# One decoder step: finished rows move into the turned rows' buffer, four diagonal tiles in place of eight, eight query-weight tiles in place of six

**Profiler page.** One profiled execution on the slowest core, in us unless ns is written; L12 is line 12 of the kernel. 1 busy time (PEld: TensorE's weight loads), 2 busy tenths in 40 slices (PEclk: granted clock), 3 DMA queues, 4 the chain that ended last, 5 costly groups with the idle time before them and its releaser, 6 DMA issues.

```text
span 3534.0 us, 52997 instructions
## 1 busy us (share of the span) xinstructions
PE 3216.1 (91%) x17651; PEld 1704.5 (48%) x17651; DVE 2408.4 (68%) x5831; ACT 826.9 (23%) x2031; POOL 2116.3 (60%) x2229
## 2 busy tenths in 40 slices
PE   4998998699999989999999999989999999989877
PEld 2665665454545454445444544454445444534422
DVE  5464324767766776677667766776677677877785
ACT  2322101122122212321222122222222222221211
POOL 0011900466667666776676667666776676676664
PEclk9999999899999999999999999999999999999999
DMA  4345132799999999999999999999999999999997
GB/s 161 101 125 144 47 111 77 278 365 387 409 408 408 405 409 399 403 396 409 396 402 396 408 402 399 397 409 402 398 399 409 405 394 389 409 408 399 393 382 301
DMA packets 388701, 1213.88 MB, mean 343 GB/s; under 512 B 50066, under 2 KB 97558, under 8 KB 388304
## 3 DMA queue, kind: packets, MB, share of 16 engines
q0 software_dynamic: 302112, 1099.09, 79.6%
q1 hardware_dynamic: 84592, 109.24, 9.1%
q10 hardware_dynamic: 1728, 2.16, 0.2%
HBM read 1186.83 MB, written 31.94 MB: 345 GB/s over the span
## 4 chain that ended last, share of the span: by engine, by line
PE 50%; DMA 19%; DVE 9%; issue 6%; POOL 5%; SPq 0%; DVEq 0%; ACT 0%; POOLq 0%
PE ep_ps L1413 32%; DMA rings<-in_peer_v_dram,idx 14%; PE front_ps L1282 8%; DMA rings<-in_peer_u_dram,idx 5%; PE front_ps L1333 4%; POOL rings L733 2%; DVE rings L1785 2%; PE front_ps L1351 2%; PE ep_ps L321 2%; POOL w_o L1203 2%; POOL w_o L1210 1%; PE front_ps L1433 0%; PE front_ps L1342 0%; PE ep_ps L1418 0%; DVE top_places L1698 0%
## 5 line engine op out<-in xcount | busy, mean ns | idle before, releaser
L1413 PE MATMUL ep_ps<-rings,diag 128*128 128x512 f32 x4096 | 2005.9, 617 | 162.5 <-DMA rings<-in_peer_v_dram,idx 141.1
L733 POOL DMA_INDIRECT rings<-in_peer_u_dram,idx x1024 | 980.7, 958 | 666.3 <-issue 394.6
L1785 DVE CUSTOM_DVE_ANT_0 rings<-rings,x_ps 128x1024 f32<-128x1024 f32 x1024 | 1238.7, 1212 | 98.0 <-DMA rings<-in_peer_u_dram,idx 94.6
L733 POOL DMA_INDIRECT rings<-in_peer_v_dram,idx x1024 | 988.5, 965 | 403.5 <-issue 258.2
L1413 PEld LDWEIGHTS ep_ps<-rings,diag 128*128 128x128 f32 x4096 | 722.8, 193 | 939.9 <-issue 609.6
L1527 ACT ACTIVATE diag<-ident,act_v 128x128 f32<-128x128 f32 x1024 | 352.4, 390 | 123.1 <-PE ep_ps L1413 66.1
L1351 PEld LDWEIGHTS front_ps<-h1T,wq_ring 128*128 128x128 f32 x2304 | 288.9, 198 | 64.9 <-issue 64.9
L1351 PE MATMUL front_ps<-h1T,wq_ring 128*128 128x128 f32 (+1 forms) x2304 | 288.9, 279 | 1.2 <-issue 1.2
L1507 ACT ACTIVATE q_T<-front_ps 128x128 f32<-128x128 f32 (+1 forms) x144 | 38.3, 266 | 777.6 <-PE front_ps L1351 777.6
L491 PE MATMUL job_ps<-rings,w_ring 128*128 128x352 f32 (+2 forms) x672 | 209.0, 474 | 7.8 <-ACTq L535 3.9
L321 PE MATMUL ep_ps<-rings 128*128 128x352 f32 x576 | 198.9, 481 | 2.1 <-DMA rings<-in_w_in_dram 2.1
(11 more groups left out here) (348 smaller groups left out, 2984.8 us busy)
## 6 DMA issues: line engine op xcount, KB each, us to landing
wq_ring<-scratch_wq_tiles SPq DMA_DIRECT2D x96, 512.0 KB, 6.9
rings<-in_peer_u_dram,idx POOLq DMA_INDIRECT x1024
rings<-in_peer_v_dram,idx POOLq DMA_INDIRECT x1024
ops<-scratch_op_blocks SPq DMA_DIRECT2D x35, 256.0 KB, 8.9
scratch_wq_tiles<-in_w_q_dram SPq DMA_DIRECT2D x16, 512.0 KB, 5.2
w_ring<-in_w_in_dram SPq DMA_DIRECT2D x12, 512.0 KB, 4.0
rings<-in_w_in_dram SPq DMA_DIRECT2D x12, 512.0 KB, 7.5
xrow<-in_x_prompt_dram SPq DMA_DIRECT2D x8, 512.0 KB, 3.7
```

Of the source, the lines that this page charges most:

```text
L733: return pool.indirect_dma_start(out=ring, out_offset=None, in_=table, in_offset=bass.IndirectOffsetOnAxis(ap=index, axis=0))
L1413: mm = pe.matmul(out_ps[:, half, :], diag[:, s % RING, :], v[:, s % RING, half * 512:(half + 1) * 512], start=head == 0 and s == 0, stop=h ...
L1785: dve.tensor_tensor_reduce(u[:, s % RING, :], u[:, s % RING, :], x, 1.0, 0.0, ALU.mult, ALU.add, hu[:, par, s:s + 1]).then_inc(dots, 1)
```

**Starting point.**

| | us |
|---|---|
| three runs without profile | 3535.76, 3536.49, 3540.34; median 3536.49 |
| the profiled execution, its own time | 3535.68 |
| its span, first to last instruction | 3534.0 |
| PE busy with matmuls | 3216.1 (91%) |
| DVE busy | 2408.4 (68%) |
| POOL busy | 2116.3 (60%) |
| ACT busy | 826.9 (23%) |
| DMA bytes | 1213.88 MB, mean 343 GB/s |

**Reference program.**

```python
q = (xt @ w_q).reshape(T, 8, 2, 128)                  # 8 heads, two halves of 128
sc = einsum('thpd,hpnd->thpn', q, sub_keys)           # 128 keys per half
s_top, i_top = top_k(sc, 16)
cand = s_top[:, :, 0, :, None] + s_top[:, :, 1, None, :]   # 16 x 16 pair sums
best, pos = top_k(cand, 16)                           # 16 experts of 16,384 per head
...
hu  = einsum('tkd,td->tk', peer_u[idx], xt)           # one row of 1,024 per token and expert
act = gelu(hu) * softmax(best)
out = einsum('tk,tkd->td', act, peer_v[idx])
h2  = layer_norm(ALPHA * h1 + out)
```

**Patch.** Seven tiles get another place or size. The tile of finished rows `y_rows` goes away: `y` is now the memory of `h1T`, and ACT, before it writes `h1T` of block nb, waits for the store of block nb-2's rows. `diag` has 4 tiles (`DIAGS`) in place of 8; ACT waits for four more sums before each diagonal. `sums2` is the same memory as `sums`, so that the replacement of the first eight maxima runs in place. The ring `w_q` has NW = 8 tiles in place of 6: of the 16 tiles of a block the first eight are those that the block before used last, and eight are loaded. The samples' small vectors move from `diag` into the ring's last tile, `z_rows` into the time mix's `rk`, for which DVE gets one wait before the first step of block 1, and `samp_expert` into `ops`.

```diff
 def pick_tiles(nc, ctx, name):
-    k.sums2 = ctx.enter_context(nc.sbuf_tensor(name + "_sums2", [P, TOPK, TOPK], F32))
+    k.sums2 = k.sums
...
         DIAG_LEAD = 2
+        DIAGS = 4
...
-        NW = 6
+        NW = 8
...
-        diag = sb("diag", [P, RING, P])
+        diag = sb("diag", [P, DIAGS, P])
...
-        alpha_eye, y = sb("alpha_eye", [P, P]), sb("y_rows", [P, D])
+        alpha_eye = sb("alpha_eye", [P, P])
...
         h, h1T = sb("h_block", [P, D]), sb("h1T", [P, KT, P])
+        y = flat(h1T)
...
-        samp_rows, samp_vecs, samp_sa = diag[0:R, 0:2, :], per_head(diag[0:BH, 2:5, :]), diag[0:BH, 5, 0:HD]
-        samp_o, z_rows = sb("samp_o", [BH, 2, HD]), y[0:NS + 2, 0:CONVW]
+        samp_room = w_q[:, NW - 1]
+        samp_rows, samp_vecs, samp_sa = samp_room[0:R, 0:2, :], per_head(samp_room[0:BH, 2:5, :]), samp_room[0:BH, 5, 0:HD]
+        samp_o, z_rows = sb("samp_o", [BH, 2, HD]), flat(rk)[0:NS + 2, :]
...
-        samp_expert = sb("samp_expert", [NS, H, TOPK], U32)
+        samp_expert = ops[0:NS, 1, 3, :].rearrange("p (h k) -> p h k", h=H).bitcast(U32)
...
-                            mm = pe.matmul(out_ps[:, half, :], diag[:, s % RING, :], v[:, s % RING, half * 512:(half + 1) * 512],
+                            mm = pe.matmul(out_ps[:, half, :], diag[:, s % DIAGS, :], v[:, s % RING, half * 512:(half + 1) * 512],
...
                 elif f == H1T_AT:
+                    if nb >= 2:
+                        act.wait_ge(y_stored, 16 * (nb - 1))
                     act.wait_ge(front_pe.sem, front_pe.value(nb, "turned"))
...
                 def diagonal(s):
-                    act.wait_ge(v_used, (turn - 1) * TOPK + s + 1)
+                    act.wait_ge(v_used, (turn - 1) * TOPK + s + 1 + RING - DIAGS)
                     gate = act_v[:, 1 - par, s:s + 1] if s < TOPK else act_v[:, par, s - TOPK:s - TOPK + 1]
-                    act.activation(diag[:, s % RING, :], t.ident[:, :], ACT.Copy, scale=gate).then_inc(diag_ready, 1)
+                    act.activation(diag[:, s % DIAGS, :], t.ident[:, :], ACT.Copy, scale=gate).then_inc(diag_ready, 1)
...
             def front_slot(nb, f):
                 rows = rows_of(nb)
+                if (nb, f) == (1, 0):
+                    dve.wait_ge(samp_stored, 80)
```

More of the change, by code:

```diff
@@ L1432, in a_turn @@
                         for half in range(2):
-                            mm = pe.matmul(wide_ps[0:NS, half, :], diag[:, e, 0:NS], v[:, e, half * 512:(half + 1) * 512],
+                            mm = pe.matmul(wide_ps[0:NS, half, :], diag[:, e % DIAGS, 0:NS], v[:, e, half * 512:(half + 1) * 512],
                                            start=e == 0, stop=e == EACH - 1)
@@ L1558, in a_turn @@
                     for e in range(EACH):
-                        act.wait_ge(v_used, turn * TOPK + e + 1)
-                        act.activation(diag[:, e, 0:NS], by_token[:, :], ACT.Copy, scale=samp_hu[:, e:e + 1]).then_inc(diag_ready, 1)
+                        act.wait_ge(v_used, turn * TOPK + e + 1 + RING - DIAGS)
+                        act.activation(diag[:, e % DIAGS, 0:NS], by_token[:, :], ACT.Copy, scale=samp_hu[:, e:e + 1]).then_inc(diag_ready, 1)
             def finish(b):
```

**Effect.** The edit saved 0.6% of the run time.

The changed kernel takes 3516.39 us (median of 4 runs, 3514.34 to 3518.52) against 3536.73 us for the kernel before (4 runs, 3535.76 to 3540.34): ratio 0.994, 95% interval 0.9927 to 0.9952. That is 20.3 us less; forecast were 20.6 us less and 3516 us.

The account below looks back on a forecast made before the run. The DMA engines were taken to bound the blocks, setting when the next block's products start. 3535.68 - 20.6 = 3515.1, all other terms 0; with the median 0.8 above the profiled run, 3516 us, range 3510 to 3530.

Parts of the forecast that it names:

- The query ring: Query tile loads: 16 fewer at 1.285 us each, 2.57 us per pass, 20.6 us in all; full gain given 68%.
- The limit of about 358 GB/s: HBM limit per core from the skill; the prediction used the trace's 408 GB/s instead, 20.6 us rather than 23.4.
- the waits at the end of turn 7: PE's 4.3 to 5.2 us for `peer_v` before each new block; 2.57 us comes out of them, leaving 2 or 3.
- Four diagonals: Diagonals ACT builds for PE's sums: cost 0, at most 67 us; the rival that they stall DVE had 8%.
- the signs named: Next profile: ACT's diagonals wait more often for PE's sums (L1413), DVE's wait before the gates (L1829) stays unchanged.
- 4.6 us to spare at a turn's end: End of turn 19: sum 13 ended at 1516.08, DVE's last dot product at 1520.71, so the Gelu would not delay DVE.
- The other edits at 0: One pair-sum tile, finished rows in `h1T`, samples' rows: each cost 0; uncovered at most 0.3, 46 and 6.6 us.
- The start at 0: Two loads move from the second burst into the first: cost nothing, bounds 2 x 1.285 us lost or gained.
- Half given back: Rival, 10%: the loads' stretch shortens but the hole at the change of the block's rows grows, half the gain lost, 3526 us.

Follow-up runs that it names:

- experiment 1: The changed kernel with the query ring back at six tiles (96 loads), other edits kept: 3536.82 us, ratio 0.9998 to the kernel before.
- 2: The changed kernel with a query ring of seven tiles (88 loads): 3528.09 us, ratio 0.997 to the kernel before.
- 5: The changed kernel with a query ring of four tiles (112 loads): 3558.82 us, ratio 1.0053 to the kernel before.
- 7: The changed kernel with a query ring of nine tiles (72 loads), room made by sharing other tiles: 3509.35 us, ratio 0.9915 to the kernel before.
- 8: The changed kernel with four query tiles loaded per later pass instead of eight (48 loads), output partly wrong: 3475.74 us, ratio 0.9824 to the kernel before.
- 9: The changed kernel with no query tile loaded after the first pass (16 loads), output partly wrong: 3434.19 us, ratio 0.9707 to the kernel before.
- experiment 6: The changed kernel with two diagonal tiles instead of four: 3527.21 us, ratio 0.9969 to the kernel before.
- experiment 4: The changed kernel with the first burst's eight tiles each loaded three times, 16 more loads in the start: 3518.02 us, ratio 0.9946 to the kernel before.

**Why the prediction was right, and where not.**

**The query ring** was priced rightly: 16 loads by 1.285 us, 20.6 us, against 20.3 measured. Per block it was 2.62 us on average in the profile for 2.57 forecast. Experiments 1, 2, 5, 7, 8 and 9 put rings and loads from 112 down to 16 on one line: against the kernel before on the same chip each of them but the first, which removes no load, gives 1.19 to 1.32 us per load, and the 1.283 us from experiment 1 to 9 is 524,288 bytes at 409 GB/s, the rate that the windows show. The limit of about 358 GB/s that the Trainium skill states in "DMA: Bandwidth & Descriptors", section Specifications, doesn't hold for this core, as the prediction said. The Trainium skill's page "Perfetto Trace Analysis", section Engine Utilization, says of a core that runs alone that it can go beyond that share, to about 120%. 409 / 358 = 114% agrees; what the other core of the pair did, no row here shows.

**The step that failed** is the reading of the waits at the end of turn 7. The prediction took their 4.3 to 5.2 us as the reserve out of which the 2.57 us would be paid, and expected 2 or 3 us to be left. In block 2 they stayed at 5.2 us with eight loads, and at 5.3 us with none. The timeline after the change shows what they are:

```profile
1697.11 1.98 PE L1416 MATMUL ep_ps<-rings,diag 128*128 128x512 f32 x4 [0.57 <-DMA rings<-in_peer_v_dram,idx]
1699.68 1.98 PE L1416 MATMUL ep_ps<-rings,diag 128*128 128x512 f32 x4 [0.59 <-DMA rings<-in_peer_v_dram,idx]
1701.60 0.68 PE L1285 MATMUL front_ps<-ops 64*64 64x64 f32 x16
```

The sums start 2.57 us apart, and two gathers of 524,288 bytes at 409 GB/s take 2.56 us. The 0.57 us before each is the difference between the pace of the transfers and PE's work for a slot, as in the earlier trace rows. Of the eight waits that make the 5.2 us six are of this kind; one is 0.25 and one 1.54 us, and with no loads these two are 0.26 and 1.54. Bytes taken away earlier bring the gathers and the sums forward together, and the difference stays. The forecast came out right because the step needed only that PE waits there, and it does; the reserve itself lies elsewhere. In the queries' stretch PE's sums waited 8.4 us for `peer_v` before and 7.2 after, 0.2 with no later loads:

```profile
L1413 PE MATMUL ep_ps<-rings,diag 128*128 128x512 f32 x154 | 76.2, 621 | 8.5 <-DMA rings<-in_peer_v_dram,idx 8.4
```

```profile
L1416 PE MATMUL ep_ps<-rings,diag 128*128 128x512 f32 x154 | 74.6, 609 | 7.2 <-DMA rings<-in_peer_v_dram,idx 7.2
```

The reserve was also larger than these waits: the same 440 matmuls took PE 103.69 us before and 97.59 with no loads (the last section comes back to it). So in this block 112.2 - 97.6 = 14.6 us of it were there, and not 5.

The Trainium skill, "Perfetto Trace Analysis", section Optimization Strategy, says that the same gap repeating on an engine that should be full can mean too few buffers. The 0.57 us gaps are such a series, and here they are not that: the DMA share beside them is 1.02 or 1.03, which leaves no room for an earlier gather. That is argued from the rows; no run tried larger rings for the gathers.

**Four diagonals** cost nothing, as forecast, and by the signs named: ACT's waits for PE went from 66.1 to 548.3 us, DVE's for the Gelu before the gates were 62.9 us before (the row below) and 62.4 after. The argument, 4.6 us to spare at a turn's end, asked for more than was needed: experiment 6 has stalls of up to 5.4 us before the gates, and full blocks keep their length.

```profile
L1829 DVE SCALAR_TENSOR_TENSOR act_v<-act_v,head_total,head_ex 128x8 f32<-128x8 f32 x128 | 29.2, 228 | 84.4 <-ACT act_v L1513 62.9 <-DVE head_total L1824 17.4 <-DVE idx L692 3.9
```

**The other edits at 0** were right as a sum (experiment 1), and each place has room in the profile after: the last block's finished rows are stored at 3170.61 and `h1T` is written at 3207.67 us, 37 us later; the samples' rows go out at 670.74, and DVE takes its first step of block 1 at 686.15, not held up there.

```profile
670.74 0.26 SPq L1115 DMA_DIRECT2D out_dram<-front_shared  x1
...
686.15 0.42 DVE L1604 TENSOR_TENSOR ud<-front_ps,upper_in 128x256 f32<-128x256 f32 x1
...
3170.61 0.33 SPq L1100 DMA_DIRECT2D out_dram<-h1T  x1
...
3207.67 0.28 ACT L1507 ACTIVATE h1T<-front_ps 128x32 f32<-128x32 f32 x2 [6.39 <-PE front_ps L1345]
```

**The start at 0** was right: experiment 4 put 16 loads there, eight times the two that the change moves, and nothing came of it within the measurement.

**Half given back** didn't happen: the six blocks gained 2.62 us on average, the whole price of two loads, though single blocks gained 1.1 to 4.3. The stretch in which that rival saw the loss did not grow: from the first product beside a new block to the store of the rows it took 65.1 us before and 64.8 after, on average over five blocks.

**What to carry to other kernels.**

Where the DMA engines move a steady rate and two engines wait for them in turn, price an edit by its bytes over that rate, and ask only whether the bytes lie in that stretch: the same 8.39 MB were worth 20 us beside the turns and nothing in the start. The wait that repeated here with the same length before each sum was a difference of two paces; it was a sign of who led, and not a reserve to be spent. To see how much more can be taken, leave the work out in one kernel (experiment 9) and look for the stretch whose waits reach zero.

**What the runs showed of the hardware.**

PE's matmuls became shorter when its waits did, with no instruction changed: the 440 of the queries' stretch took 103.69, 100.95 and 97.59 us with ten, eight and no loads, at a granted clock of 0.97, 0.98 and 1.00. The timeline and windows before, inside that stretch, show one place (a whole 1.00 is the level of 2.4 GHz, 0.5 that of 1.2):

```profile
1593.35 1.99 PE L1413 MATMUL ep_ps<-rings,diag 128*128 128x512 f32 x4 [1.43 <-DMA rings<-in_peer_v_dram,idx]
1597.20 3.13 PE L1413 MATMUL ep_ps<-rings,diag 128*128 128x512 f32 x4 [1.86 <-DMA rings<-in_peer_v_dram,idx]
...
1593.00:1598.00 5.00, 2.78 (x6) 1.17 (x7) 2.93 (x11) 0.00 (x0) 3.43 (x4) 0.99 1.03 409
1598.00:1603.00 5.00, 5.00 (x21) 3.31 (x20) 4.18 (x13) 0.32 (x2) 1.89 (x3) 0.67 1.02 409
```

PE was busy for 2.78 of 5 us, and in the next 5 us the granted clock was 0.67, part of it at the lower level; the sum there took 3.13 us and not 1.9. After the change the same stretch has one such sum, 3.43 us behind a wait of 2.50. A wait alone didn't bring it: behind 1.71 us the sum took 1.98.

```profile
1609.61 1.98 PE L1416 MATMUL ep_ps<-rings,diag 128*128 128x512 f32 x4 [1.71 <-DMA rings<-in_peer_v_dram,idx]
...
1625.76 3.43 PE L1416 MATMUL ep_ps<-rings,diag 128*128 128x512 f32 x4 [2.50 <-DMA rings<-in_peer_v_dram,idx]
```

The clock is only a part of the difference. With nine tiles (experiment 7) the same 440 matmuls took 100.67 us at a granted clock of 1.00, 3.1 us more than with no loads at the same clock:

```profile
1566.80:1673.40 106.60, 100.67 (x440) 60.89 (x439) 85.23 (x267) 22.48 (x65) 73.67 (x79) 1.00 1.03 409
...
1586.65 1.88 PE L1424 MATMUL ep_ps<-rings,diag 128*128 128x512 f32 x4
1588.37 0.38 PE L1371 MATMUL front_ps<-keysT,y_rows 128*128 128x128 f32 x2
...
1591.08 1.98 PE L1424 MATMUL ep_ps<-rings,diag 128*128 128x512 f32 x4 [0.61 <-DMA rings<-in_peer_v_dram,idx]
```

In an unbroken row the sum has 1.88 us, and the next matmul starts 1.72 us after it. Behind a wait the sum has 1.98, and before a wait nothing overlaps its end. So a break adds some 0.26 us to PE's busy time, as an estimate from these rows, and this stretch has ten waits there against one with no loads. How much of that is slower work and how much the way in which the records overlap, no run shows.

So a wait for a transfer showed more than once on PE: as idle, as a longer record around it, and at places as work at the lower clock. Two stretches of the kernel before show that the lower clock need not make a block longer. Each runs from the first product beside a new block to the store of the finished rows, first those of block 1, then those of block 3:

```profile
1352.20:1416.20 64.00, 60.94 (x481) 29.43 (x480) 44.34 (x100) 17.14 (x45) 43.86 (x46) 1.00 1.01 394
...
2061.10:2126.70 65.60, 62.59 (x481) 30.08 (x480) 44.30 (x100) 17.11 (x45) 44.66 (x47) 0.97 1.00 391
```

The second is 1.6 us longer, at the lower granted clock, but the queries' stretch ahead of it is 1.9 us shorter (110.5 for 112.4). From one store of rows to the next it took 354.9 us in the first case and 355.1 in the second.
